# One row in four of the first two tiles' dot products goes from VectorE to GpSimd and ScalarE

**Trace summary.** How to read it: one execution, slowest core, us unless ns; L and a number is a source line. 1 busy time by engine, 2 the same in 40 slices (tenths; PEclk the granted TensorE clock), 3 DMA queues, 4 the chain that set the end, 5 groups by cost and what they waited for, 6 DMA issues and landing times.

```text
span 2199.7 us, 18595 instructions
## 1 busy us (share of the span) xinstructions
PE 1807.6 (82%) x5999; PEld 1250.2 (57%) x5999; DVE 1583.4 (72%) x3419; ACT 454.1 (21%) x1089; POOL 973.3 (44%) x787
## 2 busy tenths in 40 slices
PE   5977964777877876974558999999965699999999
PEld 2453841346665633653555666666655566666666
DVE  0561779857677756899998987878769956666664
ACT  1122020121222212777440000000046500000000
POOL 0000016525454554562785675566622454444452
PEclk9957977877777788986668999999987899999999
DMA  4503338787786668974889999999954499999998
GB/s 161 174 18 126 123 106 304 253 276 253 221 275 213 205 233 319 315 229 141 272 277 380 392 409 409 409 409 409 407 213 156 143 410 409 409 409 409 409 409 324
DMA packets 234729, 628.03 MB, mean 286 GB/s; under 512 B 62911, under 2 KB 75475, under 8 KB 234624
## 3 DMA queue, kind: packets, MB, share of 16 engines
q0 software_dynamic: 110592, 402.70, 49.6%
q1 hardware_dynamic: 118248, 216.79, 27.0%
q10 hardware_dynamic: 5792, 7.34, 1.0%
HBM read 613.85 MB, written 13.14 MB: 285 GB/s over the span
## 4 chain that ended last, share of the span: by engine, by line
PE 64%; DVE 27%; ACT 3%; DMA 2%; issue 2%; POOL 1%; SPq 1%; ACTq 0%; DVEq 0%; PEldq 0%; POOLq 0%
PE ps L1296 40%; DVE rows L1998 10%; PE ps L1052 6%; PE ps L1242 5%; DVE arena L1832 3%; PE ps L1136 3%; PE ps L1108 2%; PE ps L1282 2%; PE ps L1222 2%; DVE arena L2035 2%; DVE arena L2029 1%; POOL rows L988 1%; DVE arena L2048 1%; DMA arena<-in_x_prompt_dram 1%; DMA rows<-in_peer_u_dram,idx 1%
## 5 line engine op out<-in xcount | busy, mean ns | idle before, releaser
L988 POOL DMA_INDIRECT rows<-in_peer_u_dram,idx x640 | 841.7, 1315 | 1035.4 <-DVE dots L1998 558.6
L1296 PE MATMUL ps<-arena 128*128 128x512 f32 x2048 | 885.0, 595 | 12.8 <-DMA arena<-in_peer_v_dram 10.1
L1998 DVE CUSTOM_DVE_ANT_0 rows<-rows,h_rows 128x1024 f32<-128x1024 f32 x640 | 758.6, 1221 | 170.4 <-DMA rows<-in_peer_u_dram,idx 166.3
L1296 PEld LDWEIGHTS ps<-arena 128*128 128x128 f32 x2048 | 605.2, 296 | 291.6 <-issue 17.2
L1282 PE MATMUL ps<-arena 128*128 128x128 f32 x768 | 136.4, 338 | 111.5 <-ACT arena L1638 111.4
L2048 DVE SCALAR_TENSOR_TENSOR arena<-rows,dots,arena 128x1024 f32<-128x1024 f32 x128 | 164.4, 1284 | 82.8 <-DMA rows<-in_peer_v_dram,idx 81.9
L988 POOL DMA_INDIRECT rows<-in_peer_v_dram,idx x128 | 127.5, 996 | 160.4 <-DVE arena L2048 141.5
L1052 PE MATMUL ps<-arena 128*128 128x512 f32 x400 | 181.8, 614 | 13.8 <-DVE gates L1982 12.5
L1282 PEld LDWEIGHTS ps<-arena 128*128 128x128 f32 x768 | 121.8, 243 | 123.9 <-issue 123.9
L1242 PE MATMUL ps<-arena 128*128 128x256 f32 (+1 forms) x512 | 157.7, 466 | 2.3 <-ACT arena L1524 2.3
L1052 PEld LDWEIGHTS ps<-arena 128*128 128x128 f32 x400 | 78.1, 198 | 108.7 <-issue 94.2
(11 more groups left out here) (191 smaller groups left out, 1470.1 us busy)
## 6 DMA issues: line engine op xcount, KB each, us to landing
arena<-in_peer_v_dram SPq DMA_DIRECT2D x256, 512.0 KB, 6.8
arena<-in_w_in_dram SPq DMA_DIRECT2D x10, 2048.0 KB
arena<-in_peer_wq_dram SPq DMA_DIRECT2D x8, 2048.0 KB
rows<-in_peer_u_dram,idx POOLq DMA_INDIRECT x640, 8.4
arena<-in_w_out_dram SPq DMA_DIRECT2D x4, 2048.0 KB
arena<-in_cache_k_dram SPq DMA_DIRECT2D x64, 128.0 KB, 7.6
arena<-in_cache_v_dram SPq DMA_DIRECT2D x32, 256.0 KB, 5.3
arena<-in_x_prompt_dram SPq DMA_DIRECT2D x8, 512.0 KB, 7.1
```

What stands on the lines that cost most here:

```text
L988: nc.gpsimd.indirect_dma_start(rows[:, (row + k) % SLOTS, :], None, table[0], bass.IndirectOffsetOnAxis(ap=idx[:, n * GRP + k:n * GRP + k ...
L1296: ins = pe.matmul(bank(2 * s + half), coefs[:, s, :, i], vring[:, n % VRING, 512 * half:512 * (half + 1)], start=(i == 0), stop=False, ski ...
L1998: v.tensor_tensor_reduce(rows[:, r % SLOTS, :], rows[:, r % SLOTS, :], h_rows[:, e % 2, :], 1.0, 0.0, ALU.mult, ALU.add, dots[:, n * GRP + ...
```

**Timings so far.**

| | before |
|---|---|
| median of 3 runs | 2199.19 us (2197.22 to 2199.39) |
| profiled execution: time, span | 2201.41 us, 2199.7 us |
| PE busy | 1807.6 us (82%) |
| VectorE (DVE) busy | 1583.4 us (72%) |
| GpSimd (POOL) busy | 973.3 us (44%) |
| ScalarE (ACT) busy | 454.1 us (21%) |
| mean granted TensorE clock | 0.872 of full speed |

**Computes.**

```python
u = jnp.take(peer_u, eidx, axis=0)                 # 128 rows of 1024 per token
act = jax.nn.gelu(jnp.einsum('thkd,td->thk', u, xb), approximate=False)
coef = g * act
vv = jnp.take(peer_v, eidx, axis=0)
return jnp.einsum('thk,thkd->td', coef, vv)
```

**Change tried.** In the first two tiles (64 groups) the fourth row of each group is no longer VectorE's. GpSimd multiplies the slot by `h_rows` in place, after it has issued the gathers of the next group; ScalarE copies the product in place with a running sum into `dots`, at the place of the next group in the list of items. The slot comes free with ScalarE's sum. The waits that counted `rows_used` count the two semaphores.

```diff
+SHARED_GROUPS = 2 * NGRP
...
+        def is_summed(r):
+            return r < SHARED_GROUPS * GRP and r % GRP == GRP - 1
+        def summed(n):
+            return min(n // GRP, SHARED_GROUPS)
+        def wait_rows(eng, n):
+            eng.wait_ge(rows_used, n - summed(n))
+            if summed(n):
+                eng.wait_ge(product_summed, summed(n))
...
 # GpSimd, gather()
                     if row + k >= SLOTS:
-                        pool.wait_ge(rows_used, row + k - SLOTS + 1)
+                        old = row + k - SLOTS
+                        if is_summed(old):
+                            pool.wait_ge(product_summed, summed(old + 1))
+                        else:
+                            pool.wait_ge(rows_used, old + 1 - summed(old + 1))
...
+            def product(n):
+                r = u_row(n) + GRP - 1
+                e = n // NGRP
+                pool.wait_ge(rows_in[e % 2], 16 * (e // 2 + 1))
+                pool.wait_ge(row_in[r % SLOTS], 16 * (r // SLOTS + 1))
+                nc.gpsimd.tensor_tensor(rows[:, r % SLOTS, :], rows[:, r % SLOTS, :], h_rows[:, e % 2, :],
+                                        ALU.mult).then_inc(product_made, 1)
...
                     gather(peer_u, n, u_row(n))
+                    if n < SHARED_GROUPS and g:
+                        product(n - 1)
+                    if n < SHARED_GROUPS and g == NGRP - 1:
+                        product(n)
...
 # ScalarE
+            def sum_product(n):
+                r = u_row(n) + GRP - 1
+                act.wait_ge(product_made, n + 1)
+                nc.scalar.activation(rows[:, r % SLOTS, :], rows[:, r % SLOTS, :], ACT.Copy,
+                                     accum_out=dots[:, r:r + 1]).then_inc(product_summed, 1)
             def gelu(e):
-                act.wait_ge(rows_used, dotted(NGRP * (e + 1) - 1))
+                if NGRP * (e + 1) <= SHARED_GROUPS:
+                    sum_product(NGRP * (e + 1) - 1)
+                wait_rows(act, dotted(NGRP * (e + 1) - 1))
...
+                elif kind == "dots" and it[1] < 2:
+                    if it[2]:
+                        sum_product(NGRP * it[1] + it[2] - 1)
...
 # VectorE, dot_group()
                     r = u_row(n) + k
+                    if is_summed(r):
+                        continue
```

More of the change, by code:

```diff
@@ L589, in trunk @@
         rows_used = sem("rows_used")
+        product_made = sem("product_made")
+        product_summed = sem("product_summed")
         gelu_done = sem("gelu_done")
@@ L878, in load_peer_rows @@
                 if e >= 2:
-                    sp.wait_ge(rows_used, dotted(NGRP * (e - 1) - 1))
+                    wait_rows(sp, dotted(NGRP * (e - 1) - 1))
                 wait_pass_stored(sp, slot_in_pass[ORDER[e]][0])
@@ L939, in _ @@
                     stream(ENTRIES * it[1] + NKEY + it[2])
-            sp.wait_ge(rows_used, added(NGRP - 1))
+            wait_rows(sp, added(NGRP - 1))
             sp.dma_start(tile_of(y_prompt, y_sample, ORDER[LAST]), y_last).then_inc(y_last_out, 16)
@@ L1574, in gelu_group @@
                 n = NGRP * LAST + g
-                act.wait_ge(rows_used, dotted(n))
+                wait_rows(act, dotted(n))
                 d = dots[:, n * GRP:(n + 1) * GRP]
@@ L1581, in last_rows @@
                 u = ORDER[LAST]
-                act.wait_ge(rows_used, dotted(NGRP * (LAST - 1) - 1))
+                wait_rows(act, dotted(NGRP * (LAST - 1) - 1))
                 act.dma_start(h_rows[:, LAST % 2, :], h2_dram[u]).then_inc(rows_in[LAST % 2], 16)
@@ L2050, in add_rows @@
                                            op0=ALU.mult, op1=ALU.add).then_inc(rows_used, 1)
-                    dve.wait_ge(rows_used, r + 1)
+                    dve.wait_ge(rows_used, r + 1 - summed(r + 1))
             for it in vector_items:
```

**Effect.** The kernel now needs 2.2% more time.

| | before | after |
|---|---|---|
| median | 2199.19 us | 2249.04 us |
| lowest to highest of 5 | 2197.22 to 2199.39 us | 2237.68 to 2250.88 us |
| profiled execution: time, span | 2201.41, 2199.7 us | 2237.68, 2235.9 us |
| VectorE busy, idle in the span | 1583.4, 616.3 us | 1614.1, 621.8 us |
| GpSimd busy | 973.3 us | 1089.3 us |

The changed kernel is slower by 2.2%: ratio 1.0218, 95% interval 1.0199 to 1.0237, whose lower end is just under 2%. The profiled execution of after is the lowest of its five, 11 us under the median; the traces therefore explain a difference of 36 us, and the median's further 11 to 14 us have no trace. The mean granted TensorE clock was 0.866 in that execution and 0.860 to 0.862 in the other four.

What follows compares the result with a forecast made beforehand. Where the change acts no one engine was taken to bound the kernel; behind 1165 us TensorE does. The sum 2199 - 23 + 10 + 10 + 20 = 2216 us was lowered to 2212 for overlapping losses, range 2172 to 2250.

Steps and rivals of the forecast that it cites:

- the blocking of VectorE by GpSimd: Products reading two tiles beside two-tile dots may hold VectorE back; priced together with ScalarE's order at 20 us.
- The step that failed: In the other 50 groups, ScalarE reaching the fourth slot late and VectorE being held: 0.4 us each, 20 us lost.
- The saving of 23 us: VectorE's dots are 133 us of the chain; a quarter goes, 33 us, counted as 23 us of gain.
- The product's length: GpSimd's product on 1024 columns: at most about 2.3 us, eight times 0.29 us for 128 columns; 2.6 with issue.
- GpSimd as the limit: GpSimd overfull over 320-400 us, nine or ten products, 10 us lost; over 785-860 us, four products, another 10.
- ScalarE in order: The fourth slot waits for ScalarE, a group later and behind its attention and query work; within the shared 20 us.

**Why the prediction was wrong.**

The forecast was 2212 us, 13 us slower, in a range of 2172 to 2250; measured were 2249.04 us, 50 us slower, at the range's very end. The direction was right, and the blocking of VectorE by GpSimd had been named; its size was not seen.

**Main cause.** GpSimd's multiplication of two SBUF tiles takes 2.42 us and, while it runs, VectorE's dots, convolution steps and additions with two SBUF inputs do not proceed. Over the whole kernel VectorE lost 73 us of work (64 dots at 1.14 us) and was still busy 30.7 us longer, so some 104 us of its time were spent held, two thirds of the 154.9 us of products. The 52 instructions that were held took the same 104 us more than their forms take in the kernel before. In attention, where most of the loss is, 52 us of holding stand against 28.5 us of dots removed; VectorE's busy time rose by 24 us and the stage by 28, of the 43 us by which the stages from the expert picks on grew (the traces differ by 36, as an untouched stretch ahead was shorter in the second). It fell behind by some 3 us in each of the eight heads. The Trainium skill ("SBUF — State Buffer", Who interferes with whom) states that a VectorE instruction with two SBUF inputs and a GpSimd instruction that reads SBUF contend, and that the later one is blocked. The trace agrees that the two contend: a dot begun 0.23 us into a product took 3.37 us instead of 1.22, and a copy from PSUM begun within another took its usual 0.69. Which of the two is blocked cannot be read from where the records begin: a dot whose record begins 0.35 us ahead of a product's took 3.81 us, and 17 of the 52 held instructions are of this kind.

**The step that failed** is the size of one term: 0.4 us in each of some 50 groups, 20 us, for ScalarE's order and VectorE's holding together. The holding alone was 2.1 us of VectorE's time per product in attention (52 us for 25 products) and 1.6 us over the kernel (104 us for 64), four to five times the term. The term had no row behind it, though the kernel before had all that was needed to bound it: VectorE was busy three quarters of the attention stage (213.8 of 286.8 us), most of that with two-input instructions, so a product of over 2 us was likely to hit one wherever it fell. By the forecast's own terms attention would have come out about even, with 11 of the 23 us saved there and 10 us lost in its 25 groups; it grew by 28.4 us.

**The saving of 23 us** was on the right instructions but was eaten by the holding. With a quarter fewer dots, attention's dots took 116.8 us (78 of them), nearly what 103 had taken (120.2). Taking work away saves what its row says only if what replaces it leaves the other instructions of that engine alone.

**The product's length** was put at 2.3 us at most, 2.6 with issue, and was 2.345 us at the least and 2.42 on the mean: a little over the bound, under the price used. It is 1.98 times a dot's 1.22 us. The Trainium skill ("GPSIMD Engine Reference", Elementwise — side-by-side cycle accounting) gives 1.96 times for an addition of two inputs at 2048 columns; the trace agrees at 1024.

**GpSimd as the limit** was counted at 10 us in the picks and 10 in the output projection, less small savings there. The picks' stage grew by 1.1 us although GpSimd's busy time in it rose from 49.3 to 65.0 of 107 us: it had room, and VectorE stayed the longest part of the chain (75 us), though rows that landed late took 16 us of it (before 7) and gathers 6 (before 3). The output projection grew by 4.2 us. The forecast priced four products there; nine ran. The chain did pass through them (5.2% of 92.7 us, 4.8 us) and longer through the landing of rows (20 us, before 11), but shorter through gathers (7 us, before 22), while VectorE's dots rose from 6 to 16 us of it, one of them held for 3.83 us. With the savings forecast there (some 5 and 1 us) the two terms would have made these stages 5 and 9 us longer, so they were too large.

**ScalarE in order** was named and is visible, but second. In attention GpSimd waited 80 us for slots that ScalarE had yet to sum, while it had waited 133 us for VectorE's dots before; 25.4 of the stage's 28.4 us had been lost before the one such wait that came onto the chain could act, and of ScalarE's sums 1.0 us lay on the chain until then, so by the chain this cost some 4 us there at most. In the query stage VectorE's busy time is unchanged (121.7 and 121.3 us) with 14 products held against it, while ScalarE's rose from 96.5 to 111.2 of some 150 us; its part of the chain rose from 4 to 22 us, VectorE's fell from 50 to 33, and the stage is 5.2 us longer. How the 15 us that the other stages grew divide among late slots, ScalarE and held instructions is open. Open too is the cause of the 11 us between the profiled execution and the median; the untraced executions had a mean granted clock of 0.860 to 0.862, the traced one 0.866.

**What to carry to other kernels.**

Before work is moved from VectorE to GpSimd, list what VectorE runs meanwhile: if it reads two SBUF tiles, GpSimd's time has to be counted on VectorE as well, and an elementwise product there took twice the time of the instruction that it replaced. Look for a place where VectorE is idle or works from PSUM (copies there kept their 0.69 us); one SBUF input was safe for a reduction (1.22 us) and not for a shift (2.32 us instead of 0.18). That such a place pays was not run here. In the trace after, compare the mean durations of instructions that were not changed, sorted by where their inputs lie: here busy time rose while work fell, and that was time held, which no list of waits shows.

**What was not expected of the hardware.**

A held VectorE instruction is recorded as busy, not as waiting: a dot of 3.37 us holds about 2.1 us of standing still, and where such a dot is on the chain (616.37 us), 3.18 us of it, its own work included, stand as "issue". Product lengths hardly changed (2.345 to 2.853 us) while dots reached 3.8 us: what GpSimd itself waited, as far as the products' records hold it, is at most 0.5 us a product. Its true wait may be longer and stand in no record of a product: 21 of the 64 begin 0.89 to 0.93 us into a dot, more than chance would bring there, and convolution steps that take 0.34 or 0.48 us were held for 2.8 us, longer than the product's 2.35. How the waiting divides between the two engines is open.
